# Gate stage of an expert layer: one gate buffer per tile, two U blocks between the banks and two behind them

**Profile.** How to read it: one execution, slowest core, us unless ns; L and a number is a source line. 1 busy time by engine, 2 the same in 40 slices (tenths; PEclk the granted TensorE clock), 3 DMA queues, 4 the chain that set the end, 5 groups by cost and what they waited for, 6 DMA issues and landing times. The chain is left out here.

```text
span 3874.0 us, 57189 instructions
## 1 busy us (share of the span) xinstructions
PE 3543.3 (91%) x21442; PEld 3112.0 (80%) x21442; DVE 2408.4 (62%) x5270; ACT 1135.4 (29%) x2194; POOL 1654.9 (43%) x1451
## 2 busy tenths in 40 slices
PE   4989799987979979999999989995999999999996
PEld 2989789876769979999999989995667666667674
DVE  3562234444621148999999989995555555555565
ACT  4443223222431112222222226764121112111212
POOL 0120234442211002444444432222788888887663
PEclk7999899998989989999999999997999999999998
DMA  4111111112432137999999988999999999999996
GB/s 170 39 39 57 70 53 55 61 44 77 142 112 81 42 138 248 321 325 326 323 326 325 324 294 228 265 269 246 373 370 374 366 372 373 371 375 391 374 377 247
DMA packets 476671, 907.10 MB, mean 234 GB/s; under 512 B 200112, under 2 KB 275120, under 8 KB 474672
## 3 DMA queue, kind: packets, MB, share of 16 engines
q0 software_dynamic: 143056, 510.27, 36.4%
q1 hardware_dynamic: 333408, 394.12, 30.5%
HBM read 780.26 MB, written 123.99 MB: 233 GB/s over the span
## 5 line engine op out<-in xcount | busy, mean ns | idle before, releaser
L2516 DVE TENSOR_TENSOR peer_y<-peer_y,stored_pv 128x512 f32<-128x512 f32 x504 | 344.0, 685 | 478.6 <-PE stored_pv L2572 478.6
L2426 POOL DMA_INDIRECT stored_rows<-in_peer_v,peer_idx x512 | 522.9, 1021 | 180.2 <-issue 139.3
L1921 POOL DMA_INDIRECT topk_ug<-in_peer_u_rows,peer_idxU x320 | 368.9, 1153 | 489.8 <-DVE topk_ug L1949 423.7
L2570 PE MATMUL stored_pv<-peer_xh 128*128 128x512 f32 x1024 | 406.9, 397 | 14.5 <-DVE peer_xl L2501 14.5
L2571 PE MATMUL stored_pv<-peer_xl,peer_xh 128*128 128x512 f32 x1024 | 400.1, 391 | 0.0
L2572 PE MATMUL stored_pv<-peer_xh,peer_xl 128*128 128x512 f32 x1024 | 399.3, 390 | 0.0
L1949 DVE SCALAR_TENSOR_TENSOR topk_ug<-topk_ug,topk_row 128x1024 f32<-128x1024 f32 x320 | 386.2, 1210 | 1.9 <-DMA topk_ug<-in_peer_u_rows,peer_idxU 1.3
L2458 ACT ACTIVATE peer_xh<-stored_Vr 128x1024 fp32r<-128x1024 f32 x128 | 134.5, 1051 | 825.0 <-PE stored_pv L2572 822.7
L1804 PE MATMUL topk_pu<-peer_xh 128*128 128x384 f32 x864 | 291.2, 337 | 27.3 <-DVE peer_xl L1791 27.2
L1786 ACT ACTIVATE topk_act<-topk_pu 128x384 f32<-128x384 f32 x216 | 106.3, 492 | 670.3 <-PE topk_pu L1806 655.1
L1804 PE MATMUL topk_pu<-peer_xh,topk_Uh 128*128 128x384 f32 x864 | 292.1, 338 | 0.0
(11 more groups left out here) (377 smaller groups left out, 8512.4 us busy)
## 6 DMA issues: line engine op xcount, KB each, us to landing
stored_Vr<-in_peer_v SPq DMA_DIRECT2D x128, 512.0 KB, 6.9
topk_Ur<-in_peer_u SPq DMA_DIRECT2D x110, 512.0 KB, 6.1
acts<-topk_act SPq DMA_DIRECT2D x216, 192.0 KB, 5.1
gates<-gates_G SPq DMA_DIRECT2D x40, 1024.0 KB, 13.0
stored_C<-acts SPq DMA_DIRECT2D x128, 320.0 KB
stored_G<-gates SPq DMA_DIRECT2D x128, 320.0 KB
scan_w<-in_w_mod SPq DMA_DIRECT2D x16, 1024.0 KB, 8.3
front_wr<-in_w_feat SPq DMA_DIRECT2D x20, 512.0 KB, 3.5
```

Source lines behind the costliest of these rows:

```text
L1921: pool.indirect_dma_start(ug[n % len(ug)][:], None, dram["peer_u_rows"], bass.IndirectOffsetOnAxis(which, 0)).then_inc(ug_in[n % len(ug)], 16)
L2426: pool.indirect_dma_start(buffer(g, j), None, dram["peer_v"].rearrange("a b d -> (a b) d"), bass.IndirectOffsetOnAxis(idx[:, n:n + 1], 0)) ...
L2516: nc.vector.tensor_tensor(dst, dst, bank(r)[:], ALU.add).then_inc(y_added, 1)
L2570: mm(bank(r)[:], Ch[p][j][:, t], Vh[p][j][:, cols], start=(new and j == 0), stop=False)
```

**Timings so far.**

| what | us |
|---|---|
| median of three runs | 3870.41 (3869.7 to 3878.45) |
| the profiled execution | 3876.15, span 3874.0 |
| TensorE busy over the span | 3543.3 (91%) |
| VectorE busy over the span | 2408.4 (62%) |
| ScalarE busy over the span | 1135.4 (29%) |
| copies from PSUM to `G`, first and last start | 2322.9 and 2667.5 |

**Reference program.**

```python
def block(xb):                                   # xb: 128 tokens
    ...                                          # top 16 of 128 x 128 experts, for each of 8 heads
    e = (i1 * PEER_NKEYS + i2).reshape(T, PEER_HEADS * PEER_TOPK)
    gate = jax.nn.softmax(cv, axis=-1).reshape(T, PEER_HEADS * PEER_TOPK)
    act = jax.nn.gelu(jnp.einsum('ted,td->te', u_tab[e], xb).astype(jnp.float32))
    coef = (gate * act).astype(xb.dtype)
    return jnp.einsum('te,ted->td', coef, v_tab[e])
```

**Modification.**

`G` becomes one buffer of 128 x 128 x 128. A tile is stored once, when its last bank is read, in four DMAs that ScalarE issues, in runs of 128 tokens in place of 64. Of a tile's four U blocks, two are done between the banks, half a chunk after every fourth one, and two in one piece after the last bank. ScalarE's roundings and GELUs of those two come after its four issues, and the next tile's first copy to `G` waits for the store. SyncE is left with the stores of `acts`.

```diff
--- before.py
+++ after.py
@@ -2133,14 +2133,15 @@
     nc, dram = core.nc, core.dram
     TG = 4
     RING = 4
-    HALF = P // 2
     BANKS = P // TG
     A = GATE_AHEAD
     PARTS = 4
-    UNITS_U = 2 * NTU * A
+    WITHIN = A // 2
+    UNITS_U = 2 * NTU * WITHIN
     UNIT_AT = [(u + 1) * BANKS // UNITS_U - 1 for u in range(UNITS_U)]
-    LOW_AT = [n * BANKS // A for n in range(A)]
-    HIGH_AT = [n * BANKS // A + 4 for n in range(A)]
+    LOW_AT = {1: 0, 8: 1, 24: 2}
+    HIGH_AT = {2: 1, 17: 2}
+    assert A == 4
     R = GATE_RING
     with Stage(core, "gates") as st:
         iota = st.sb("iota", [P, P])
@@ -2159,7 +2160,7 @@
         at = lambda n: ((TOPK_DOTS + n) // SLOTS, (TOPK_DOTS + n) % SLOTS)
         ug_in = [st.sem(f"ug_in{i}") for i in range(len(ug))]
         row_in, dotted = st.sem("row_in"), st.sem("dotted")
-        G = [st.sb(f"G{i}", [P, P, HALF]) for i in range(2)]
+        G = st.sb("G", [P, P, P])
         pg = [st.psum(f"pg{i}", [P, TG, P]) for i in range(RING)]
         RAWS = 2 - A % 2
         ahead = Ahead(core, st, R, RAWS, TILES * TOPK_AHEAD, xh, xl)
@@ -2168,7 +2169,7 @@
         minus_made, apart_made, fourth_made = st.sem("minus_made"), st.sem("apart_made"), st.sem("fourth_made")
         used = st.sem("used")
         read = st.sem("read")
-        g_out = [st.sem(f"g_out{i}") for i in range(2)]
+        g_out = st.sem("g_out")
         kept = st.sem("kept")
         block = st.block()
 
@@ -2188,11 +2189,13 @@
                 u_rows(n)
             for t in range(WIDE):
                 for b in range(BANKS):
-                    if b in LOW_AT and t * A + (LOW_AT.index(b) + RAWS) < BLOCKS:
-                        ahead.load(pool, t * A + (LOW_AT.index(b) + RAWS), LOW_AT.index(b))
+                    if b in LOW_AT and t * A + (LOW_AT[b] + RAWS) < BLOCKS:
+                        ahead.load(pool, t * A + (LOW_AT[b] + RAWS), LOW_AT[b])
                     for n in dots_after(t, b):
                         if n + len(ug) < GATE_DOTS:
                             u_rows(n + len(ug))
+                if t * A + (A - 1 + RAWS) < BLOCKS:
+                    ahead.load(pool, t * A + (A - 1 + RAWS), A - 1)
 
         @block.vector
         def _(dve):
@@ -2218,7 +2221,7 @@
             for t in range(WIDE):
                 for b in range(BANKS):
                     if b in LOW_AT:
-                        ahead.low(dve, t * A + LOW_AT.index(b), LOW_AT.index(b))
+                        ahead.low(dve, t * A + LOW_AT[b], LOW_AT[b])
                     i = b % 2
                     dve.wait_ge(used, t * BANKS + (b + 3))
                     four = core.slotT[:, 2, bass.ds(t * P + (LEAD + b * TG), TG)].unsqueeze(2).to_broadcast([P, TG, P])
@@ -2229,6 +2232,7 @@
                     last.then_inc(hot, 1)
                     for n in dots_after(t, b):
                         dot(n)
+                ahead.low(dve, t * A + (A - 1), A - 1)
 
         @block.tensor
         def _(pe):
@@ -2248,13 +2252,22 @@
                         u = UNIT_AT.index(b)
                         n = u // (2 * NTU)
                         ahead.products(pe, t * A + n, n, u // 2 % NTU, u % 2)
+                for n in range(WITHIN, A):
+                    for c in range(NTU):
+                        ahead.products(pe, t * A + n, n, c)
+
+        def store(queue, t):
+
+            queue.wait_ge(read, (t + 1) * BANKS + RING)
+            for part in range(0, P, P // PARTS):
+                some = slice(part, part + P // PARTS)
+                dst = dram["gates"][some, :, t * P:(t + 1) * P].rearrange("a b t -> b a t")
+                queue.dma_start(dst, G[:, some, :]).then_inc(g_out, 16)
 
         @block.scalar
         def _(act):
             ahead.begin(act=act)
             act.sem_inc(read, RING)
-            act.sem_inc(g_out[0], 16 * PARTS)
-            act.sem_inc(g_out[1], 16 * PARTS)
             slot = lambda n: slice(LEAD + n * TG + MINE, LEAD + n * TG + MINE + 1)
 
             def distance(n):
@@ -2280,46 +2293,33 @@
                     more = t * BANKS + b + FOURTH - 1
                     if more < WIDE * BANKS:
                         distance(more)
-                    if b % (BANKS // 2) == 0:
-                        act.wait_ge(g_out[b // (BANKS // 2)], 16 * PARTS * (t + 1))
-                    half, at = b // (BANKS // 2), b % (BANKS // 2) * TG
+                    if b == 0 and t > 0:
+                        act.wait_ge(g_out, 16 * PARTS * t)
                     act.wait_ge(used, t * BANKS + (b + 1 + RING))
-                    nc.scalar.activation(G[half][:, :, at:at + TG], pg[b % RING][:].rearrange("p t i -> p i t"), ACT.Copy)\
+                    nc.scalar.activation(G[:, :, b * TG:(b + 1) * TG], pg[b % RING][:].rearrange("p t i -> p i t"), ACT.Copy)\
                         .then_inc(read, 1)
                     if more < WIDE * BANKS:
                         fourth_of(more)
                     if b in HIGH_AT:
-                        n = HIGH_AT.index(b) + 1
-                        if t * A + n < BLOCKS:
-                            ahead.high(act, t * A + n, n)
-                    for m in range(NTU * A):
+                        ahead.high(act, t * A + HIGH_AT[b], HIGH_AT[b])
+                    for m in range(NTU * WITHIN):
                         if UNIT_AT[2 * m + 1] + 1 == b:
                             ahead.gelu(act, t * A + m // NTU, [m % NTU])
-                ahead.gelu(act, t * A + (A - 1), [NTU - 1])
-
-        def store_half(queue, t, half):
-
-            queue.wait_ge(read, t * BANKS + ((half + 1) * (BANKS // 2) + RING))
-            for part in range(0, P, P // PARTS):
-                some = slice(part, part + P // PARTS)
-                dst = dram["gates"][some, :, bass.ds(t * P + half * HALF, HALF)].rearrange("a b t -> b a t")
-                queue.dma_start(dst, G[half][:, some, :]).then_inc(g_out[half], 16)
+                store(act, t)
+                ahead.gelu(act, t * A + (WITHIN - 1), [NTU - 1])
+                ahead.high(act, t * A + (A - 1), A - 1)
+                ahead.gelu(act, t * A + (A - 2))
+                if t + 1 < WIDE:
+                    ahead.high(act, t * A + A, A)
+                ahead.gelu(act, t * A + (A - 1))
 
         @block.sync
         def _(sp):
-            def tile(t):
-                for n in range(A):
-                    ahead.store(sp, t * A + n)
-                    if n == (A - 1) // 2 - A % 2:
-                        store_half(sp, t, 0)
-                store_half(sp, t, 1)
-
             sp.dma_start(row[:], dram["rows"][:, at(0)[0] * D:(at(0)[0] + 1) * D]).then_inc(row_in, 16)
-            with sp.Fori(0, WIDE) as t:
-                tile(t)
+            with sp.Fori(0, BLOCKS) as n:
+                ahead.store(sp, n)
             ahead.stored(sp, BLOCKS)
-            for i in range(2):
-                sp.wait_ge(g_out[i], 16 * PARTS * (WIDE + 1))
+            sp.wait_ge(g_out, 16 * PARTS * WIDE)
 
 
 
```

**After the run.** Run time went up by 3.2%.

The changed kernel takes 4005.03 us (median of four runs, 3996.13 to 4016.47) beside 3874.43 us for the kernel before (median of four): by the ratio of the runs 1.0325 times as long, 95% interval 1.0302 to 1.0348, about 126 us more. (The two medians lie 131 us apart.) That is slower, as forecast, but outside the range of 3900 to 3980 us.

The account below looks back on a forecast made before the run. VectorE and TensorE were taken to share the gate stage's limit. With half their overlap gone, four tiles of 86 us, a last of 61 and 34 us more give 439 us against 369, 70 more: 3940 us, range 3900 to 3980.

Parts of the forecast that it names:

- Two U blocks behind the banks take TensorE 17 us, in which VectorE idles: Gate stage, behind each tile's banks: 8 x 2.16 = 17 us of TensorE, with little VectorE work beside it.
- The store's issues hold ScalarE for some 15 us: At each tile's end: four store issues occupy ScalarE some 15 us, from 14.4 us alone and 16.5 in traffic.
- The tail of 28 us: Behind a tile's banks: TensorE works 4.3 us, waits for the GELU behind ScalarE's issues, then has 13 us left.
- 439 were forecast: Gate stage in all: four tiles of 86 us, a last of 61, and 34 for its tail and last activations.
- Longer pieces relieve the DMA engines, but that pays little: Gate stage: relieved DMA engines gain only the few us a tile in which VectorE was idle before.
- A tile before, 69 us, is VectorE's work hidden under TensorE's: Gate stage before the change: about 63 us of VectorE work a tile, under TensorE work of nearly equal size.

**Why the prediction was right in direction and wrong in size.**

The changed kernel lost about 126 us where 70 were forecast. The main cause is the one buffer for a whole tile, stored in one go at the tile's end: with all U blocks (TensorE's pieces of `gelu(U x)`) put back between the banks (the gates of four tokens each), and only the one buffer and its store kept, the kernel still took 4001.8 us, 125 us over the kernel before. The buffer's 8.4 MB can only leave when the last bank is read, and the next tile's first copy from PSUM needs it empty. This drain, from the first issue to the last landing, takes some 33 to 38 us with the DMA engines full, while VectorE has about 6 to 12 us of work; under the banks the DMA engines then run at a share of 0.46 to 0.51. With the store on a queue of its own, so that neither ScalarE nor any GELU stood behind its issues, the kernel still took 3997 us, and each tile's first copy waited 17 to 19 us for the store alone. With two half buffers in the place of the one, and nothing else changed but the stores that go with them, it took 3922 us. So with two U blocks behind the banks the buffer is worth 75 us. The 48 us by which this kernel still lies over the kernel before (3874 us) belong to the new order of the U blocks and to stores of activations that ScalarE now issues; with a sixteenth of the store left it was 39 us. The two prices can't be charged each to its part alone, because the drain and the U blocks fill the same gap between two tiles: once the one buffer is there, the new order costs nothing that can be measured (1.0332 times the kernel before with the old order, 1.0325 with the new).

- *Two U blocks behind the banks take TensorE 17 us, in which VectorE idles: right, and enough for a loss.* With almost no store the gap between two tiles was 19.6 us, TensorE was busy in all of it and VectorE for 6.4 us.
- *The store's issues hold ScalarE for some 15 us: the mis-sized term.* The value came from four issues of 1 MB each (14.4 to 16.5 us); those of the change carry 2 MB, and they hold ScalarE for 20.55 us. Only the number of issues had been carried over, not the bytes. Against 15 us that is 5.5 us in each of the four gaps.
- *The tail of 28 us was built from one chain, the GELU behind the issues: the step that failed.* That chain is there and ended last, but the wait of the next tile's first copy for the landing of the last piece was put at nothing, without a reason. In the changed kernel the store landed about 35 us after a tile's last copy to `G`, and the next tile's first copy came 1.6 to 3.3 us after that. So with issues of 15 us, too, the gap would have been some 35 us and not 28 (an estimate from these landings). With all U blocks back between the banks and the store as in the change, the first copy came 34.1 us after the last one of the tile before, released by that landing, and the kernel took 4001.8 us. Two waits that end within about 3 us of each other can't be undone one at a time: with the store moved from ScalarE's queue to SyncE's the kernel took 4006.0 us.
- *Smaller sums.* The measured stage is 497 us where 439 were forecast: 39 us of the difference lie in four gaps (37.8 us for 28), 13 in the banks (61.3 us a phase for 58 to 61), 5 at the end (39 for 34). Part of the gap is TensorE's own: when it came back from the wait of 15.6 us its granted clock was 0.50, the lower level of 1.2 GHz, for about 5 us, and its matmuls started 0.32 us apart in place of 0.17; for about 14 of them that is some 2 us a tile.
- *Longer pieces relieve the DMA engines, but that pays little: not tested by itself.* Under the banks the DMA engines were relieved because the store had left them. There it paid nothing that shows: a tile's banks took 61.3 us on average with the engines at 0.46, and 61.2 us with two halves and a share of 0.74.
- *A tile before, 69 us, is VectorE's work hidden under TensorE's: right in the main.* With the old order and the store moved behind the banks these took 61 to 63 us, VectorE busy in 61.2 of the first 62.8 us. Part of the 69 us was waiting: in the kernel before, GELUs stood 40 us in all (9 times, at most 7.2 us) behind stores of activations, which stood behind a half's four issues in SyncE's queue.

The Trainium skill, in "Trainium Kernel Development and Optimization", section Best Practices, asks to double-buffer so that DMA overlaps with compute; this case's runs agree, with 75 us between one buffer and two halves of the same total size. The Trainium skill, in the same page's section Key Constraints, says that DMAs issued from several engines run on the same 16 DMA engines, and that issuing from several at once saves only the time of the issue. The runs fit it: the store took the kernel 4006.0 us from SyncE's queue and 4005.0 us from ScalarE's, though from SyncE's the activations' stores stood behind it.

What stays open: the order of the U blocks and the drain were not taken apart to the last microsecond. In the run with two halves the activations' stores also moved to ScalarE's queue. The new order with two halves and all stores on SyncE's queue took 3962.8 us, 41 us more; there GELUs waited 86 us in all for activation stores behind the issues, which fits the 41 us but was not tested by itself. The run with a sixteenth of the store also changed what the stage behind reads, so its 39 us are not the price of the order to the microsecond.

**What to carry to other kernels.**

A buffer that is written over a whole tile and stored at its end turns a transfer that ran beside the work into one that stands between two tiles; two halves of the same total size kept half of it beside here. When a prediction prices such a change, write down every wait that the next first write stands behind (the issues in the queue, the landing, stores queued behind them), scale each by its bytes, and take the longest. When taking one of them away changes nothing, look for another that ends at nearly the same time before giving up the explanation.

**What the runs showed of the hardware.**

A long DMA issue isn't free for the engine that makes it: of the four in a store of the changed kernel the first took 0.37 to 0.39 us and the other three 5.4 to 7.4 us, so the issues ran at about the pace of the transfer (an estimate: 2 MB at the 290 GB/s of that stretch are 7.2 us), and ScalarE did nothing else for 20.55 us. With a sixteenth of the bytes the later ones took 0.5 to 0.9 us each.

Stores in pieces twice as long (512 bytes in place of 256) did not halve the DMA time. In the kernel before, SyncE's queue moved 34,718 packets in 70 us with 62.1% of 16 engines' time, 20.0 ns a packet, nearly all of 256 bytes (2470 to 2540 us); with one buffer, ScalarE's store and all U blocks back between the banks 16,448 packets of 512 bytes took 87.1% of 34.2 us, 29.0 ns each. For the same bytes that is a factor of about 1.4. Both were read beside other traffic, which took 38% and 14% of the engines' time. The Trainium skill, in "DMA: Bandwidth & Descriptors", section Specifications, gives 512 bytes as the least transfer for line rate; here 512-byte pieces with the engines full moved about 290 to 300 GB/s, while the stage behind, mostly with loads in rows of 2.5 to 4 KB, moved 383 GB/s (2700 to 2760 us of the kernel before). So 512 bytes did not reach the highest rate seen here; whether that is the size, or stores against loads, no run tells.
